# An encoder block whose feed-forward up projections are computed by Strassen's seven products

### What does this kernel compute?

```python
# D_MODEL 2048, D_FF 5632
h = _layernorm(ALPHA * h + mix, ln1_g[l], ln1_b[l])
ff = (jax.nn.silu(h @ w_ffn_gate[l]) * (h @ w_ffn_up[l])) @ w_ffn_down[l]
h = _layernorm(ALPHA * h + ff, ln2_g[l], ln2_b[l])
```

### Which lines change?

The first column group stays as it was. The other ten go in five pairs (blocks). In each pair the gate projections stay plain (8 pieces, `plain`). The up projections are taken as a 2 x 2 product of quarters: tokens by tile (128), the inner dimension by halves (1024), columns by group (512). The seven products of Strassen's scheme (Winograd's form) replace the eight of the plain way. Each product has two half-products of 12 matmuls (`product`), so 14 in a pair. Four forms of the activations are made once. Four sums of weight pieces per half, eight in a pair, are made on VectorE as whole 128 x 2048 pieces (`sum_t1` to `sum_t4`) ahead of the splits; the seven results stand in six banks of PSUM, and VectorE combines them (`take_sums`, `gate_first`, `gate_second`, `gate_others`). The hi parts of the half-products rotate through three buffers, those of the plain pieces through three. The turned results of the ten groups wait in DRAM until the down projection starts, and are fetched and split there (`fetch_ff`, `round_ff`, `lo_of_ff`); `z` is saved to DRAM and brought back to make room.

```diff
+BLOCKS, PLAIN, PRODUCTS, TAKEN = 5, 8, 14, 6
...
+W_A, W_D, W_B, W_E, W_F, W_H, W_G0, W_G1 = range(8)
+WEIGHT = (W_A, W_D, W_B, W_E, W_F, W_H, W_A, W_D, W_B, W_E, W_F, W_G0, W_G1, W_H)
...
+            for p in range(BLOCKS):
+                done = PRODUCTS * p
+                sp.wait_ge(part_used, done + 1)
+                load_part(p, 1, W_A)
+                save_ff(2 * p - 1 if p else 0)
+                load_plain(p, 3)
+                sp.wait_ge(part_used, done + 3)
+                load_part(p, 1, W_B)
+                if p:
+                    save_ff(2 * p)
+                load_plain(p, 4)
+                sp.wait_ge(part_used, done + 4)
+                load_part(p, 1, W_E)
+                load_plain(p, 5)
+                load_plain(p, 6)
+                if p == BLOCKS - 1:
+                    break
+                sp.wait_ge(part_used, done + 7)
+                load_part(p + 1, 0, W_A)
+                load_plain(p, 7)
+                sp.wait_ge(part_used, done + 9)
+                load_part(p + 1, 0, W_B)
+                sp.wait_ge(part_used, done + 10)
+                load_part(p + 1, 0, W_E)
+                load_plain(p + 1, 0)
+                sp.wait_ge(part_used, done + 12)
+                load_part(p + 1, 0, W_G0)
+                load_plain(p + 1, 1)
+                sp.wait_ge(part_used, done + 13)
+                load_part(p + 1, 1, W_G1)
+                load_plain(p + 1, 2)
...
+            fetch_ff(0)
+            fetch_ff(1)
...
+            for m in range(6, 11):
+                load_down(m)
+                fetch_ff(m)
...
+            def part_split(p, j):
+                k = PRODUCTS * p + j
+                if k >= 3:
+                    act.wait_ge(part_used, k - 2)
+                part_ready(act, p, j)
+                act.activation(part_hi[:, k % 3, :], part_of(WEIGHT[j]), ACT.Copy).then_inc(part_h, 1)
...
+            split_hi(Nth(n + 4))
+            split_hi(Nth(n + 5))
+            round_form(F_A5)
+            ended(n + 4)
+            wait_taken(act, g - 1)
+            act.activation(silu[:, 1], pair[g % 2][:], ACT.Silu).then_inc(pair_free[g % 2], 1)
+            split_hi(Nth(n + 6))
+            round_form(F_S2)
+            round_form(F_N4)
+            round_form(F_S3)
+            split_hi(Nth(n + 7))
+            for p in range(BLOCKS):
+                part_split(p, 0)
+                part_split(p, 1)
+                plain_split(p, 0)
+                if p:
+                    take_gate(p - 1, 1)
+                part_split(p, 2)
+                plain_split(p, 1)
+                part_split(p, 3)
+                part_split(p, 4)
+                plain_split(p, 2)
+                part_split(p, 5)
+                plain_split(p, 3)
+                part_split(p, 6)
+                part_split(p, 7)
+                plain_split(p, 4)
+                part_split(p, 8)
+                take_gate(p, 0)
+                part_split(p, 9)
+                plain_split(p, 5)
+                copy_first(p)
+                part_split(p, 10)
+                part_split(p, 11)
+                plain_split(p, 6)
+                part_split(p, 12)
+                part_split(p, 13)
+                plain_split(p, 7)
...
+            def part_split(p, j):
+                dve.wait_ge(part_h, PRODUCTS * p + j + 1)
+                w = WEIGHT[j]
+                dve.tensor_tensor(part_lo_of(w), part_of(w), part_hi[:, (PRODUCTS * p + j) % 3, :].bitcast(F32),
+                                  ALU.subtract).then_inc(part_l, 1)
...
+            def sum_t1(p, s):
+                dve.wait_ge(part_in[W_A], 16 * (2 * p + s + 1))
+                dve.wait_ge(part_in[W_B], 16 * (2 * p + s + 1))
+                used(p, s, 2, 8)
+                dve.tensor_tensor(part_of(W_D), part_of(W_A), part_of(W_B), ALU.add).then_inc(part_sum, 1)
+            def sum_t2(p, s):
+                dve.wait_ge(part_in[W_E], 16 * (2 * p + s + 1))
+                dve.wait_ge(part_sum, 4 * (2 * p + s) + 1)
+                used(p, s, 5, 11)
+                dve.tensor_tensor(part_of(W_F), part_of(W_D), part_of(W_E), ALU.add).then_inc(part_sum, 1)
+            def sum_t3(p, s):
+                dve.tensor_tensor(part_of(W_B), part_of(W_B), part_of(W_E), ALU.add).then_inc(part_sum, 1)
+            def sum_t4(p, s):
+                w = (W_G0, W_G1)[s]
+                dve.wait_ge(part_in[w], 16 * (p + 1))
+                dve.wait_ge(part_sum, 4 * (2 * p + s) + 2)
+                used(p, s, 6, 14)
+                dve.tensor_tensor(part_of(W_H), part_of(W_F), part_of(w), ALU.add).then_inc(part_sum, 1)
+            def take_sums(p):
+                first, x1, x2, x3 = sums[:, 0, :], sums[:, 1, :], sums[:, 2, :], sum_more[:]
+                dve.wait_ge(first_copied, p + 1)
+                dve.wait_ge(part_used, PRODUCTS * p + 11)
+                dve.tensor_tensor(x3, first, s_pair(0), ALU.add).then_inc(bank_read, 1)
+                dve.wait_ge(bank_read, TAKEN * p + 1)
+                dve.tensor_tensor(x1, x3, side[2][:], ALU.add).then_inc(bank_read, 1)
+                dve.wait_ge(bank_read, TAKEN * p + 2)
+                chain(dve.tensor_tensor(x2, side[1][:], x1, ALU.subtract))
+                dve.tensor_tensor(x3, side[1][:], x3, ALU.subtract).then_inc(bank_read, 1)
+                dve.wait_ge(bank_read, TAKEN * p + 3)
+                dve.tensor_tensor(x3, x3, side[3][:], ALU.add).then_inc(bank_read, 1)
+            def gate_first(p):
+                x0 = sums[:, 0, :]
+                dve.wait_ge(part_used, PRODUCTS * p + 13)
+                dve.tensor_tensor(x0, x0, side[0][:], ALU.add).then_inc(bank_read, 1)
+                dve.wait_ge(gate_taken, 2 * p + 1)
+                dve.wait_ge(bank_read, TAKEN * p + 5)
+                dve.tensor_tensor(silu[:, 0, 0, :], x0, silu[:, 0, 0, :], ALU.mult).then_inc(ff_made, 1)
+            def gate_second(p):
+                x1 = sums[:, 1, :]
+                dve.wait_ge(part_used, PRODUCTS * p + 14)
+                dve.tensor_tensor(x1, x1, s_pair(1), ALU.add).then_inc(bank_read, 1)
+                dve.wait_ge(bank_read, TAKEN * p + 6)
+                dve.tensor_tensor(silu[:, 0, 1, :], x1, silu[:, 0, 1, :], ALU.mult).then_inc(ff_made, 1)
+            def gate_others(p):
+                dve.wait_ge(gate_taken, 2 * p + 2)
+                dve.wait_ge(bank_read, TAKEN * p + 4)
+                dve.tensor_tensor(silu[:, 1, 0, :], sum_more[:], silu[:, 1, 0, :], ALU.mult).then_inc(ff_made, 1)
+                dve.tensor_tensor(silu[:, 1, 1, :], sums[:, 2, :], silu[:, 1, 1, :], ALU.mult).then_inc(ff_made, 1)
+            def lo_of_form(f):
+                dve.wait_ge(form_h, f + 1)
+                dve.tensor_tensor(form_lo[:, f], form_raw[:, f], form_hi[:, f].bitcast(F32), ALU.subtract).then_inc(form_l, 1)
+            n, g = FIRST["ffn"], GROUP["ffn"]
+            a11, a12 = act_sum[:, 0:8, 0:P], act_sum[:, 8:16, 0:P]
+            a21, a22 = act_sum[:, 0:8, P:T], act_sum[:, 8:16, P:T]
+            split_lo(Nth(n + 4))
+            dve.wait_ge(turned_l, 16)
+            dve.tensor_tensor(act_sum[:], act_hi.bitcast(F32), act_lo.bitcast(F32), ALU.add).then_inc(act_summed, 1)
+            split_lo(Nth(n + 5))
+            dve.wait_ge(act_summed, 1)
+            dve.tensor_tensor(form_raw[:, F_A5], a21, a22, ALU.subtract).then_inc(form_made, 1)
+            dve.wait_ge(form_made, 1)
+            dve.tensor_tensor(form_raw[:, F_S2], form_raw[:, F_A5], a11, ALU.subtract).then_inc(form_made, 1)
+            dve.wait_ge(form_made, 2)
+            dve.tensor_tensor(form_raw[:, F_N4], form_raw[:, F_S2], a12, ALU.add).then_inc(form_made, 1)
+            dve.tensor_tensor(form_raw[:, F_S3], a11, a21, ALU.subtract).then_inc(form_made, 1)
+            split_lo(Nth(n + 6))
+            lo_of_form(F_A5)
+            sum_t1(0, 0)
+            split_lo(Nth(n + 7))
+            part_split(0, 0)
+            lo_of_form(F_S3)
+            sum_t2(0, 0)
+            part_split(0, 1)
+            for p in range(BLOCKS):
+                if p:
+                    sum_t1(p, 0)
+                    part_split(p, 0)
+                    gate_first(p - 1)
+                    sum_t2(p, 0)
+                    part_split(p, 1)
+                    gate_second(p - 1)
+                sum_t3(p, 0)
+                plain_split(p, 0)
+                if p:
+                    turn_ff(2 * p - 1)
+                else:
+                    dve.wait_ge(piece_used, n + 8)
+                    wait_taken(dve, g)
+                    dve.tensor_tensor(silu[:, 1], plain_pair()[:], silu[:, 1], ALU.mult).then_inc(pair_free[(g + 1) % 2], 1)
+                    wait_taken(dve, g + 1)
+                    turn_ff(0)
+                    lo_of_form(F_N4)
+                    lo_of_form(F_S2)
+                sum_t4(p, 0)
+                if p:
+                    gate_others(p - 1)
+                part_split(p, 2)
+                plain_split(p, 1)
+                if p:
```

(209 more changed lines are left out.)

167 lines of the change are left out of this document (141 added, 26 removed).

### What does the profiler show before the change?

How to read it: one execution, slowest core, us unless ns; L and a number is a source line. 1 busy time by engine, 2 the same in 40 slices (tenths; PEclk the granted TensorE clock), 3 DMA queues, 4 the chain that set the end, 5 groups by cost and what they waited for, 6 DMA issues and landing times.

```text
span 1759.3 us, 19595 instructions
## 1 busy us (share of the span) xinstructions
PE 1746.8 (99%) x8412; PEld 1468.6 (83%) x8412; DVE 1024.7 (58%) x883; ACT 774.6 (44%) x651; POOL 82.4 (5%) x77
## 2 busy tenths in 40 slices
PE   9999999999999999999999999999999999999999
PEld 8888888998888888888887888888888888888887
DVE  5765656677766745444676764555555555554445
ACT  5454544454445444434454523444444444443332
POOL 0000002222211300000000000000000000000000
PEclk9999999999999999999999999999999999999999
DMA  9666655455444557656887826777777777755553
GB/s 344 236 249 217 213 190 182 158 179 183 164 166 159 175 196 256 223 190 239 267 272 255 342 82 197 217 218 216 212 225 220 223 212 216 267 194 194 195 196 130
DMA packets 118019, 372.46 MB, mean 212 GB/s; under 512 B 8384, under 2 KB 43584, under 8 KB 99904
## 3 DMA queue, kind: packets, MB, share of 16 engines
q1 hardware_dynamic: 111808, 360.37, 61.5%
q10 hardware_dynamic: 6144, 11.14, 1.7%
HBM read 347.23 MB, written 23.59 MB: 211 GB/s over the span
## 4 chain that ended last, share of the span: by engine, by line
PE 95%; DMA 2%; DVE 2%; ACT 0%; issue 0%; SPq 0%; ACTq 0%
PE pair L1553 25%; PE pair L1555 25%; PE pair L1554 25%; PE pair L1527 8%; PE pair L1525 4%; DMA raw<-in_stream 2%; PE side L1630 2%; DVE weight_lo L998 1%; PE pair L1537 1%; PE pair L1538 1%; PE pair L1539 1%; PE pair L1524 1%; PE pair L1509 0%; PE side L1685 0%; PE side L1663 0%; PE side L1669 0%
## 5 line engine op out<-in xcount | busy, mean ns | idle before, releaser
L998 DVE TENSOR_TENSOR weight_lo<-raw,weight_hi 128x2048 fp32r<-128x2048 f32 x293 | 673.4, 2299 | 600.6 <-ACT weight_hi L689 599.3
L689 ACT ACTIVATE weight_hi<-raw 128x2048 fp32r<-128x2048 f32 x293 | 561.6, 1917 | 813.1 <-DMA raw<-in_stream 812.8
L1553 PE MATMUL pair<-weight_hi,act_both 128*128 128x512 f32 x1312 | 517.2, 394 | 3.1 <-DVE weight_lo L998 3.1
L1555 PE MATMUL pair<-weight_hi,act_both 128*128 128x512 f32 x1312 | 511.5, 390 | 0.0
L1554 PE MATMUL pair<-weight_lo,act_both 128*128 128x512 f32 x1312 | 511.4, 390 | 0.0
L1553 PEld LDWEIGHTS pair<-weight_hi,act_both 128*128 128x128 f32 x1312 | 246.8, 188 | 54.8 <-issue 4.1
L1555 PEld LDWEIGHTS pair<-weight_hi,act_both 128*128 128x128 f32 x1312 | 246.7, 188 | 51.8
L1554 PEld LDWEIGHTS pair<-weight_lo,act_both 128*128 128x128 f32 x1312 | 246.7, 188 | 50.7 <-issue 0.2
L1527 PE MATMUL pair<-act_both,weight_hi 128*128 128x512 f32 x600 | 211.3, 394 | 0.0
L1525 PE MATMUL pair<-act_both,weight_lo 128*128 128x256 f32 x640 | 172.8, 280 | 0.0
L1553 PE MATMUL pair<-weight_hi,ff_hi 128*128 128x512 f32 x352 | 136.9, 389 | 0.0
(11 more groups left out here) (237 smaller groups left out, 1598.0 us busy)
## 6 DMA issues: line engine op xcount, KB each, us to landing
raw<-in_stream SPq DMA_DIRECT2D x294, 1024.0 KB, 5.4
scratch<-spill ACTq DMA_DIRECT2D x40, 256.0 KB, 4.2
ln_rows<-in_ln_rows SPq DMA_DIRECT2D x6, 1024.0 KB, 9.3
gate<-scratch SPq DMA_DIRECT2D x12, 512.0 KB, 6.8
ff_scratch<-ff_blocks SPq DMA_DIRECT2D x11, 512.0 KB, 3.6
ff_land<-ff_scratch SPq DMA_DIRECT2D x44, 128.0 KB, 6.5
extra_raw<-in_stream SPq DMA_DIRECT2D x4, 1024.0 KB, 8.5
raw<-in_stream SPq DMA_DIRECT2D x4, 512.0 KB, 9.0
```

Of the source, the lines that this page charges most:

```text
L689: act.activation(hi_of(n), raw_of(n), ACT.Copy).then_inc(extra_h if extra(n) else h_ready, 1)
L998: dve.tensor_tensor(lo_of(n), raw_of(n), hi_of(n).bitcast(F32), ALU.subtract)\
L1553: pe.matmul(out, hi[:, k0 + k, tok], w_hi[:, k, :], start=first and k == 0, stop=False)
L1555: mm = pe.matmul(out, lo[:, k0 + k, tok], w_hi[:, k, :], start=False, stop=last and k == 3)
```

### What were the times without the change?

| | |
|---|---|
| time, median of 3 runs | 1757.08 us (1756.82 to 1757.49) |
| span of the profiled execution | 1759.3 us |
| TensorE matmul busy | 1746.8 us (99%), 8412 matmuls |
| VectorE busy | 1024.7 us (58%) |
| ScalarE busy | 774.6 us (44%) |
| GpSimd busy | 82.4 us (5%) |
| mean granted TensorE clock | 0.999 of full speed |
| moved by DMA | 372.46 MB, mean 212 GB/s |

### Faster or slower?

Slower: a run takes 0.64% more time than it did.

The changed kernel takes 1767.93 us (median of 4 runs, 1766.25 to 1770.84) against 1757.28 us: slower by 10.65 us, ratio 1.0064 (95% interval 1.0052 to 1.0076). On another chip it took 1771.31 us, ratio 1.0070 (1.0047 to 1.0093). The profiled execution, the slowest of the four, took 1770.84 us, with a span of 1769.0 us.

The account below looks back on a forecast made before the run. TensorE was taken to bound the feed-forward, with VectorE paying: 1730 us if nothing waited; 27 us saved less 18 (seams), 10 (start), 3 (down projection) and a few for handoffs gave 1762 us, range 1749 to 1778.

Parts of the forecast that it names:

- The saving: TensorE's feed-forward: 24 of 384 matmuls go in each pair of groups, 5.4 us of 86.7, 27.1 us over five pairs.
- The seams: Between pairs: VectorE's 32 us of work against 29.8 us of matmuls stops TensorE about 4.5 us at each of four, some 18.
- The start: First pair, before the third half-product: VectorE also makes the activation forms, 9 to 10 us of stops.
- The down projection: Fetched results are split between the weights, with a round trip that three buffers barely cover: 3 us.
- Handoffs between engines: Passing work between engines adds a few us more, on top of seams, start and down projection.

Follow-up runs that it names:

- the repeated execution: The changed kernel run once more, unaltered, beside the two runs with fewer bytes: 1771.31 us, ratio 1.0070 to the kernel before.

### Why was the prediction right, and which term was wrong?

The forecast was slower, 1762 us, within 1749 to 1778; the kernel took 1767.9 us (ratio 1.0064).

The main cause of the outcome: the change takes 27.2 us of matmuls out (120 of 0.2267 us) and puts 39.8 us of stops of TensorE in, 30.9 us idle and the rest slower matmuls right behind them. 25.5 us of the 39.8 come from waits for VectorE, which makes the weight sums, the activation forms and the combinations, and 14.3 us from waits at the start of the down projection, where results and z, put off until then for lack of room, come through DMA queues that are already full. With the weight sums cut to 8 of their 2048 columns the kernel took 1755.0 us in place of 1767.9.

- **The saving** was put at 27.1 us; the trace gives 27.2.
- **The seams** between pairs of column groups. The prediction said that VectorE has 32 us of queued work there against 29.8 us of matmuls and starts late, 18 us over four seams. It measured 31.4 us of work without a gap, and 15.5 us lost. With the weight sums cut, TensorE was busy 370.0 of 370 us across four and a half pairs, in place of 356.6, though VectorE's queue began as late as before; so it takes VectorE's sums to make these stops, and the three buffers of hi parts and ScalarE's copies make none by themselves. With the same work in another order (the two transposes of a pair later) one of the two stops of a seam, 1.78 us at the third half-product, went. VectorE waits 4 us ahead of each seam, for a copy that waits for a buffer, so its total was not the limit, but where the work lies. Whether a fourth buffer, which would let it start sooner, would remove the stops too was not tried.
- **The start**, the first pair up to its third half-product. 9 to 10 us were forecast from VectorE's extra work there; the trace gives 10.0, and VectorE idles for only 1.3 us in that stretch. No run isolates this term.
- **The down projection** is the term that was mis-sized: 3 us forecast, for fetched results that are split between the weights with "a round trip that three buffers barely cover"; 14.3 us measured. The forecast named the round trip of a fetch and the splits, and not the bytes of all fetches at once. A piece of weights and a result every 5.44 us ask for 289 GB/s, and the full queues gave 263 and 231 GB/s in two executions of the changed kernel; z's 2 MB were not counted either. Issuing the fetch of the fifth result sooner moved the long stop from the fifth piece of weights to the sixth (1770.7 us). With seven eighths of the bytes of the last six results left out, the stops behind the first vanished from the trace; with z brought back afterwards as well, the kernel took 1760.2 us against 1771.3 us for the changed one beside it, with the same splits, and z moved alone gave 1764.5 us.
- **Handoffs between engines** were given a few us on top, about 1 us in the 1762. What they cost lies inside the three losses (start, seams, down projection), which less the saving give 12.6 us; the two traces differ by 12.4 us from the first piece where they part, so no term of their own is left over.

The total came nearer than its worst term partly by luck: the down projection was 11.3 us short, and the seams and the handoffs, put too high, took 3.5 us of that back.

Per pair the change kept little even where it worked: 85.5 us in place of 87.1 (384 matmuls of 0.2268 us), 1.6 of the 5.4 us saved. (The prediction's 86.7 us goes by 443 matmuls in a window of 100 us, which counts those cut by its edges too.)

What stays open: why the full queues gave 263 and 231 GB/s in the same stretch of two executions of one kernel, and 342 with z moved alone, and whether that alone spreads the times of one kernel by up to 11 us (1758.8 to 1769.8 us with the transposes later, against 1755.2 to 1759.1 for the kernel before beside it).

### What carries over to other kernels?

Fewer multiplications on the busy engine are worth what is left after the engine that prepares the operands has done the extra sums: add up that engine's queue over the densest stretch, not over the whole loop, and compare it with the matmuls that can run meanwhile, given the buffers. When a change puts transfers off to a later stage because it needs their room, divide all bytes of that stage by its time; moving one transfer ahead only moved the stop here, while the sum stayed.

### What did the runs show of the hardware that was not expected?

Fetching the same bytes in 4 KB rows in place of 512 B rows left the rate where it was, 247 against 246 GB/s with 7316 against 17152 packets.

After a stop of 7.06 us TensorE came back at the lower of its two clock levels: the nine matmuls from 1535.21 us took 4.00 us in place of 2.04, so the stop cost 2.0 us more than its idle time. The granted clock was 1.00 from 1525 to 1530 us, 0.74 in the next 5 us, when TensorE stood idle, and 0.57 in this window:

```profile
1535.00:1540.00 5.00, 4.79 (x13) 3.80 (x14) 2.75 (x3) 3.56 (x2) 0.00 (x0) 0.57 1.10 270
```

Slow matmuls do not always cost time. In the first pair eight of them from 1085.44 us ran at the lower level (granted clock 0.66 from 1085 to 1090 us), and TensorE then waited 1.51 us for VectorE at the third half-product. In the repeated execution none was slow there, and the wait was 3.04 us; the stretch took 42.4 us against 42.6. There the slow ones came behind that wait (0.66 from 1090 to 1095 us), with no other wait to hide in, and the way to the next seam took 79.6 us in place of 78.0.

Full queues showed a DMA share of 1.02 to 1.12 at anything from 231 to 360 GB/s, so that share does not tell how fast they are.
